# A diffusion backbone's first modulation: float32 products in 32-row strips, and another order of loads and tiles

### What does this kernel compute?

```python
def rmsnorm(x, g):
    xf = x.astype(jnp.float32)
    y = xf * lax.rsqrt(jnp.mean(xf * xf, axis=-1, keepdims=True) + EPS)
    return y.astype(x.dtype) * g

def modulate(h, shift, scale):
    return h * (1 + scale) + shift
...
        mod_x = (jax.nn.silu(c) @ w_ada[l] + b_ada[l])[:, None, :]
        mod_c = (jax.nn.silu(c_ctx) @ w_ada[l] + b_ada[l])[None, None, :]
        sh1x, sc1x, g1x, sh2x, sc2x, g2x = jnp.split(mod_x, 6, axis=-1)
        sh1c, sc1c, g1c, sh2c, sc2c, g2c = jnp.split(mod_c, 6, axis=-1)

        hx = modulate(rmsnorm(x_lat, g_attn[l]), sh1x, sc1x)
        hc = modulate(rmsnorm(x_ctx, g_attn[l]), sh1c, sc1c)
        aqx, akx, avx, bqx, bkx, bvx = split_cols(hx @ w_in[l])
        aqc, akc, avc, bqc, bkc, bvc = split_cols(hc @ w_in[l])
...
```

### Which lines change?

All four groups are multiplied in float32, with a stationary operand of 32 columns instead of 128 (`silu_strip`). Contraction tile k = 4 * half + j goes to the output rows 32j to 32j+31 of one bank, so that four products write four row strips; the four strips are summed when the rows are turned into columns, by a product with two pick columns. The high and low halves of groups 1 and 3 (8 conversions on ScalarE, 8 subtractions on VectorE) are gone. Group 1 is loaded ahead of x, both are multiplied ahead of the stats, and the weights of units 1 to 3 are loaded earlier. TensorE takes the tiles k = 0, 1 of both units, then group 2, then k = 2, 3 of both, then group 3; before, it took group 2, unit 0's four tiles, group 3, and then unit 1's four tiles.

```diff
@@ -39,12 +39,11 @@
 K_STEP = {0: 2, 1: 4}
 FIRST_ADA = 2 * KT
 FIRST_GROUP = 4
-PIECE = 1024
-PIECES = FIRST_GROUP * D // PIECE
-FIRST_FULL = (0, 2)
-FIRST_SPLIT = (1, 3)
 EARLY = KT // 2
-HI_RING = 6
+STRIP = 32
+STRIPS = P // STRIP
+ROW_BANKS = 4, 5
+SUM_BANK, SUM_AT, COL_AT = 7, 256, 288
 ADA_GROUP = 2
 LEAD_MORE = 4
 LEADS_AHEAD = [2, 2, 2, 2, 2, 2]
...
@@ -835,11 +835,8 @@
     sqt = place("sqt", [P, 2, TOK], f32, R_O)
     ht = place("ht", [P, 2, TOK], f32, R_O + 6 * KB)
     ada_first = place("ada_first", [P, FIRST_ADA, D], f32, R_H)
-    first_lo = place("first_lo", [P, FIRST_ADA, D], f32r, R_H)
-    hi_home = [R_QKV + (36 + 4 * i) * KB for i in range(HI_RING // 2)] + [R_O + (12 + 4 * i) * KB for i in range(HI_RING // 2)]
-    first_hi = [place(f"first_hi{i}", [P, PIECE], f32r, hi_home[i]) for i in range(HI_RING)]
-    silu_wide = place("silu_wide", [P, KT, P], f32r, R_QKV + 16 * KB)
-    mod_row = place("mod_row", [4, FIRST_ADA * P], f32, R_QKV + 20 * KB)
+    silu_strip = place("silu_strip", [P, KT, STRIP], f32, R_QKV + 16 * KB)
+    mod_row = place("mod_row", [P, FIRST_ADA * P], f32, R_QKV + 20 * KB)
     ada_b = [place(f"ada_b{i}", [P, D], f32, R_O + (14 + 4 * i) * KB) for i in range(2)]
     ada_junk = place("ada_junk", [P, D], bf16, R_O + 12 * KB)
 
...
@@ -1200,15 +1192,16 @@
                     sp.dma_start(dst[:, half], first_in[g, :, half]).then_inc(first_ada_loaded[2 * g + h], 16)
 
             load_first(0)
+            load_first(1)
             sp.dma_start(x_sb[:, 0:KT // 2, :], x_in[:, 0:KT // 2, :]).then_inc(x_half_loaded, 16)
             sp.dma_start(x_sb[:, KT // 2:KT, :], x_in[:, KT // 2:KT, :]).then_inc(x_loaded, 16)
-            load_first(1)
             load_unit(0, first=True)
+            load_unit(1, first=True)
             for g in range(2, n_first):
                 load_first(g)
-            load_unit(1, first=True)
+            load_unit(2)
             load_c()
-            load_unit(2)
+            load_unit(3)
             sp.dma_start(tabs[:, :, :], tab_in).then_inc(tab_loaded, 16)
 
             lead = FIRST_ADA
@@ -1216,8 +1209,6 @@
                 for j in range(n):
                     load_lead(lead + j)
                 lead += n
-                if c == RING:
-                    load_unit(3)
                 load_unit(c)
             units(RING + len(LEADS_AHEAD), wo_unit(0) + RING + RAW)
 
...
@@ -1435,9 +1426,6 @@
                             if i == 0 and k == SPREAD_AT:
                                 part_spread(2 * l, 1)
                     return
-                for y in units[1:]:
-                    for k in range(EARLY):
-                        first_tile(y, k)
                 for k in range(EARLY, KT):
                     for y in units:
                         first_tile(y, k)
@@ -1753,49 +1741,47 @@
 
             def first_modulation():
 
-                pe.wait_ge(silu_lo_done, 1)
+                pe.wait_ge(silu_strip_done, 1)
                 width = FIRST_GROUP * P
+                k_unit, v_unit = plans[0]["units"][:FIRST_TILES]
+
+                def rows(g, half):
+                    w = ada_first[:, g * FIRST_GROUP:(g + 1) * FIRST_GROUP, :].rearrange("p a k -> p (a k)")
+                    pe.wait_ge(first_ada_loaded[2 * g + half], 16)
+                    if half == 0 and g >= len(ROW_BANKS):
+                        pe.wait_ge(mod_row_copied, g - len(ROW_BANKS) + 1)
+                    for j in range(STRIPS):
+                        k = half * STRIPS + j
+                        mm = nc.tensor.matmul(ps[j * STRIP:(j + 1) * STRIP, ROW_BANKS[g % 2], 0:width], silu_strip[:, k, :],
+                                              w[:, k * width:(k + 1) * width], start=half == 0, stop=half == 1)
+                    if half:
+                        mm.then_inc(first_used, 1)
 
                 def columns(g):
                     pe.wait_ge(mod_row_copied, g + 1)
                     for c in range(g * FIRST_GROUP, (g + 1) * FIRST_GROUP):
-                        mm = nc.tensor.transpose(ps[:, 4, 4 * c:4 * c + 4], mod_row[:, c * P:(c + 1) * P],
-                                                 ident[0:4, 0:4])
+                        mm = nc.tensor.matmul(ps[:, SUM_BANK, COL_AT + 2 * c:COL_AT + 2 * c + 2], mod_row[:, c * P:(c + 1) * P],
+                                              sm[:, S_PICK:S_PICK + 2], start=True, stop=True)
                     mm.then_inc(first_mod_done, 1)
 
-                def full_group(g):
-                    w = ada_first[:, g * FIRST_GROUP:(g + 1) * FIRST_GROUP, :].rearrange("p a k -> p (a k)")
-                    for k in range(KT):
-                        if k % (KT // 2) == 0:
-                            pe.wait_ge(first_ada_loaded[2 * g + 2 * k // KT], 16)
-                        mm = nc.tensor.matmul(ps[:, g, 0:width], silu_wide[:, k, :].bitcast(f32),
-                                              w[:, k * width:(k + 1) * width], start=k == 0, stop=k == KT - 1)
-                    mm.then_inc(first_used, 1)
-
-                def split_piece(g, p):
-                    w = first_lo[:, g * FIRST_GROUP:(g + 1) * FIRST_GROUP, :].rearrange("p a k -> p (a k)")
-                    q = FIRST_SPLIT.index(g) * PIECES + p
-                    pe.wait_ge(first_lo_done, q + 1)
-                    for k in range(p * KT // PIECES, (p + 1) * KT // PIECES):
-                        at = k * width - p * PIECE
-                        nc.tensor.matmul(ps[:, g, 0:width], silu_wide[:, k, :],
-                                         first_hi[q % HI_RING][:, at:at + width], start=k == 0, stop=False)
-                        mm = nc.tensor.matmul(ps[:, g, 0:width], silu_wide[:, k, :],
-                                              w[:, k * width:(k + 1) * width], start=False, stop=k == KT - 1)
-                    mm.then_inc(first_used, 1)
-
-                full_group(0)
+                rows(0, 0)
+                rows(0, 1)
+                rows(1, 0)
+                rows(1, 1)
                 first_norm_stats()
-                for p in range(PIECES):
-                    split_piece(1, p)
                 first_norm_spread()
                 columns(0)
                 columns(1)
-                full_group(2)
-                for k in range(EARLY):
-                    first_tile(plans[0]["units"][0], k)
-                for p in range(PIECES):
-                    split_piece(3, p)
+                for y in (k_unit, v_unit):
+                    for k in range(EARLY // 2):
+                        first_tile(y, k)
+                rows(2, 0)
+                rows(2, 1)
+                for k in range(EARLY // 2, EARLY):
+                    for y in (k_unit, v_unit):
+                        first_tile(y, k)
+                rows(3, 0)
+                rows(3, 1)
                 columns(2)
                 columns(3)
 
@@ -1904,20 +1890,11 @@
                 A(h_hi[:, k, t0:t1], ht[:, k % 2, t0:t1], ACT.Identity,
                   bias=mod[:, g, l * N_ADA + sh + k:l * N_ADA + sh + k + 1]).then_inc(h_hi_done, 1)
 
-            def piece_hi(q):
-
-                g, p = FIRST_SPLIT[q // PIECES], q % PIECES
-                act.wait_ge(first_ada_loaded[2 * g + 2 * p // PIECES], 16)
-                if q >= HI_RING:
-                    act.wait_ge(first_used, 1 + q - HI_RING + 1)
-                w = ada_first[:, g * FIRST_GROUP:(g + 1) * FIRST_GROUP, :].rearrange("p a k -> p (a k)")
-                A(first_hi[q % HI_RING][:, :], w[:, p * PIECE:(p + 1) * PIECE], ACT.Copy).then_inc(first_hi_done, 1)
-
             def copy_row(g):
 
-                act.wait_ge(first_used, (1, 1 + PIECES, 2 + PIECES, 2 + 2 * PIECES)[g])
+                act.wait_ge(first_used, g + 1)
                 width = FIRST_GROUP * P
-                A(mod_row[:, g * width:(g + 1) * width], ps[0:4, g, 0:width], ACT.Copy).then_inc(mod_row_copied, 1)
+                A(mod_row[:, g * width:(g + 1) * width], ps[:, ROW_BANKS[g % 2], 0:width], ACT.Copy).then_inc(mod_row_copied, 1)
 
             def first_norm_hi():
                 sqrt_table()
@@ -1926,37 +1903,25 @@
                     if d == KT // 2:
                         act.wait_ge(x_loaded, 16)
                     square_x(d, 0, 0, TOK, d)
-                piece_hi(0)
-                piece_hi(1)
-                stats_sd(("norm", 0, 0), (5, 0, 0), n_tiles(norms[0]), D)
-                piece_hi(2)
-                piece_hi(3)
+                copy_row(0)
+                stats_sd(("norm", 0, 0), (SUM_BANK, SUM_AT, 0), n_tiles(norms[0]), D)
+                copy_row(1)
                 unit_hi(0)
-                copy_row(0)
-                copy_row(1)
+                unit_hi(1)
                 for k in range(EARLY):
                     for i in range(2):
                         part_hi(0, i, k)
                     if k == EARLY - 2:
-                        piece_hi(4)
-                piece_hi(5)
-                copy_row(2)
-                piece_hi(6)
```

(71 more changed lines are left out.)

### Where does the old version spend its time?

One profiled execution on the slowest core, in us unless ns is written; L12 is line 12 of the kernel. 1 busy time (PEld: TensorE's weight loads), 2 busy tenths in 40 slices (PEclk: granted clock), 3 DMA queues, 4 the chain that ended last, 5 costly groups with the idle time before them and its releaser, 6 DMA issues.

```text
span 1676.5 us, 25959 instructions
## 1 busy us (share of the span) xinstructions
PE 1635.8 (98%) x9530; PEld 1388.5 (83%) x9530; DVE 1100.1 (66%) x1730; ACT 769.0 (46%) x1277; POOL 640.8 (38%) x328
## 2 busy tenths in 40 slices
PE   6999999999999999999999999999999999999997
PEld 4888888778888888888888887888878888888887
DVE  6978777889875575776245775778776753353356
ACT  5656766662443312332133434666664542343243
POOL 0458562310042243333432317765332244444442
PEclk9999999999999999999999999999999999999999
DMA  9511000045132243343334422100113233233232
GB/s 393 205 60 39 26 26 26 26 147 205 51 120 94 101 143 118 116 136 131 122 113 138 151 101 89 39 27 26 39 39 113 76 103 104 95 100 99 90 100 89
DMA packets 44509, 168.24 MB, mean 100 GB/s; under 512 B 4736, under 2 KB 4736, under 8 KB 42496
## 3 DMA queue, kind: packets, MB, share of 16 engines
q1 hardware_dynamic: 41760, 158.08, 28.3%
q10 hardware_dynamic: 2656, 8.91, 1.4%
HBM read 161.73 MB, written 5.24 MB: 100 GB/s over the span
## 4 chain that ended last, share of the span: by engine, by line
PE 73%; DVE 3%; issue 1%; POOL 1%; ACT 1%; DMA 1%; DVEq 0%; SPq 0%; ACTq 0%
PE ps L1412 22%; PE ps L1413 22%; PE ps L1414 22%; PE ps L1544 2%; PE ps L1558 2%; PE ps L1577 1%; PE ps L1578 1%; DVE sqsum L2424 1%; POOL w_lo L1287 0%; POOL p_sb L1334 0%; DMA c_mid<-c_spill_d 0%; DMA w_raw<-w_d 0%; DVE nb L2637 0%; DVE junk_mid L2348 0%; PE ps L1378 0%
## 5 line engine op out<-in xcount | busy, mean ns | idle before, releaser
L1287 POOL TENSOR_TENSOR w_lo<-w_raw,w_hi 128x1024 fp32r<-128x1024 f32 x175 | 443.5, 2537 | 821.8 <-ACT w_hi L1882 786.4
L1412 PE MATMUL ps<-h_both,w_hi 128*128 128x512 f32 (+1 forms) x1592 | 563.1, 354 | 5.9 <-DVE h_both L2459 4.5
L1413 PE MATMUL ps<-h_both,w_hi 128*128 128x512 f32 (+1 forms) x1592 | 554.8, 349 | 0.0
L1414 PE MATMUL ps<-h_both,w_lo 128*128 128x512 f32 (+1 forms) x1592 | 554.2, 348 | 0.0
L1412 PEld LDWEIGHTS ps<-h_both,w_hi 128*128 128x128 f32 x1592 | 301.4, 189 | 51.7 <-issue 10.8
L1414 PEld LDWEIGHTS ps<-h_both,w_lo 128*128 128x128 f32 x1592 | 301.3, 189 | 39.2
L1413 PEld LDWEIGHTS ps<-h_both,w_hi 128*128 128x128 f32 x1592 | 301.8, 190 | 36.2 <-issue 0.2
L1882 ACT ACTIVATE w_hi<-w_raw 128x1024 fp32r<-128x1024 f32 x188 | 198.5, 1056 | 195.1 <-PE ps L1414 169.3
L1412 PE MATMUL ps<-a_hi,w_hi 128*128 128x512 f32 (+1 forms) x552 | 191.6, 347 | 1.2 <-DVE a_lo L2852 1.2
L1413 PE MATMUL ps<-a_lo,w_hi 128*128 128x512 f32 (+1 forms) x552 | 191.3, 347 | 0.0
L1414 PE MATMUL ps<-a_hi,w_lo 128*128 128x512 f32 (+1 forms) x552 | 191.0, 346 | 0.0
(11 more groups left out here) (189 smaller groups left out, 2390.5 us busy)
## 6 DMA issues: line engine op xcount, KB each, us to landing
w_raw<-w_d SPq DMA_DIRECT2D x188, 512.0 KB, 3.5
ada_b<-ada_d SPq DMA_DIRECT2D x56, 512.0 KB, 4.3
ada_first<-first_d SPq DMA_DIRECT2D x8, 1024.0 KB, 19.6
ada_lead<-ada_d SPq DMA_DIRECT2D x12, 512.0 KB, 5.0
ada_mid<-ada_d SPq DMA_DIRECT2D x12, 512.0 KB, 6.1
x_sb<-x_d SPq DMA_DIRECT2D x2, 1536.0 KB, 12.7
x_sb<-x_d ACTq DMA_DIRECT2D x1, 3072.0 KB, 11.9
x_spill_d<-x_sb ACTq DMA_DIRECT2D x1, 2048.0 KB, 7.5
```

Of the source, the lines that this page charges most:

```text
L1287: nc.gpsimd.tensor_tensor(w_lo[:, c % RING, :], w_raw[:, c % RAW, :], w_hi[:, c % RING, :].bitcast(f32), ALU.subtract).then_inc(w_lo_done, 1)
L1412: nc.tensor.matmul(out, lh, rh, start=first, stop=False)
L1413: nc.tensor.matmul(out, lh, rl_, start=False, stop=False)
L1414: return nc.tensor.matmul(out, ll, rh, start=False, stop=last)
```

### What were the times without the change?

| | |
|---|---|
| time, median of 3 runs | 1680.4 us (1680.02 to 1681.14) |
| span of the profiled execution | 1676.5 us |
| PE (TensorE) busy | 1635.8 us, 98% |
| DVE (VectorE) busy | 1100.1 us, 66% |
| ACT (ScalarE) busy | 769.0 us, 46% |
| POOL (GpSimd) busy | 640.8 us, 38% |
| PE busy in 0 to 62 us | about 47 of 62 us |
| mean granted TensorE clock | 0.994 |

### What did the forecast say?

The kernel was taken to end when TensorE ends (PE busy 98% of the span), so early delays pass on almost whole. The terms summed to +2.6 us, and about 1 us more for half clock: 1683.8 us, range 1679.5 to 1688.

### Did it help?

The kernel now needs 0.61% more time.

The changed kernel takes 1690.1 us (median of 4 runs, 1688.34 to 1692.57), beside 1680.66 us for the one before in the same session: a ratio of 1.0061, with a 95% interval of 1.0048 to 1.0074, or 9.4 us more. It is slower, as forecast, but the forecast was 1683.8 us, and the time lies above its range.

A forecast was written before the change was run, and what follows sets the result against it.

The forecast's parts named there:

- The row products get cheap: Row products of a float32 group on TensorE: strips run at once, so 7.13 us falls to a quarter, about 1.8 us.
- x and the stats 5 us later: Loads before the stats: x comes 2.1 MB later, stats move from 22.81 to 27.8 us, spread starts at about 31.1.
- The first tile at the same time as before: First tile of unit 0 on TensorE: ready at about 39.1 us, where it ran at 39.04 before.
- The last group's columns 3.0 us later: Columns of the last group on TensorE: made at 51.8 us instead of 48.75, behind eight tiles, two groups and a copy.
- The addition 0.4 us shorter: Addition after the last group's columns: shorter by 0.4 us; VectorE then makes four more tiles at PE's rate, as before.
- About one us for tiles at half clock: Tiles on TensorE at half clock: about 1 us more, on top of the sum of +2.6 us.
- The way to the other side: Full clock through spread and columns, last columns before 47 us: the kernel then takes 1677.5 us; chance of faster 0.14.

### Why was the prediction right about the direction and wrong about the size?

The main cause of the slowdown is the new order on TensorE: the last two groups of the modulation are multiplied behind and between eight tiles, and nothing is left to do while VectorE and ScalarE work on their columns (the modulation turned over the partitions). TensorE stood idle for 4.98 us there. With the two groups put directly behind the first columns, their columns ahead of the last four early tiles, and all loads as in the change, the kernel took 1679.3 us, a ratio of 1.0002 to the kernel before, where the changed one is at 1.0061. The late x is the second cause, smaller by the traces: with x late and the early tiles of unit 1 (the value unit) behind the last columns again, the ratio was still 1.0034, and with x first as well 1.0007. It makes the chain begin later and mostly at half clock (0.50 in 28 to 34 us), and whether that costs anything depends on the order: in the kernel at 1.0002 x was just as late.

**The row products get cheap: right.** It was said that four strips run at once and a group falls from 7.1 to about 1.8 us. It measured 1.93 us. The gain is 3.7 (7.13 over 1.93), where the quarter estimated from the six products of the earlier trace rows means 4.

**x and the stats 5 us later: right.** Stats moved from 22.81 to 27.81 us, and the spread began at 31.11, where 31.1 was said.

**The first tile at the same time as before: nearly right.** It was put at 39.1 and came at 40.10. Spread and columns took 5.0 us (31.11 to 36.09), not the 3.5 that were allowed. The 3.5 was an estimate: spread and columns took some 2.1 us before, at a clock of 1.00 (30.46 to 32.5 us), and behind the wait of 6.28 us ahead of the stats the clock was 0.50. In the changed kernel that wait was 11.62 us, and the clock was 0.50 from 28 to 34 us, 0.65 in 34 to 35 and 1.00 in 35 to 36. The spread, the norm's factors brought to all partitions, was at half clock and took 2.93 us for 1.50, nearly twice as long, and the columns have a new form: 0.12 us for a record at full clock against 0.08 before, with weights of 128 rows (192 ns to load) instead of 4 (136 ns).

**The last group's columns 3.0 us later: this is the step that failed.** The sum was eight tiles (8.4), two groups (3.5) and a copy (0.7), that is 12.6 us from the first tile. By the trace, the last columns end 17.1 us after it, so they came 8.1 us later than before instead of 3.0. The missing 5.1 us are: the start, 1.0 late; the first four tiles mostly at half clock (0.50 in 40 to 44 us), 6.57 us instead of 4.2; the column products themselves, 1.95 us where the sum had the copy and 0.4 of columns as before, 0.8 more; and 0.9 of small waits and of switches between tiles and groups. The four early tiles of unit 1 and the second group in front of the last one were rightly seen as the reason.

**The addition 0.4 us shorter: wrong in sign.** The addition itself got shorter, but it began 0.9 us after the columns (0.04 before), since VectorE made the low half of unit 2 first. From the end of the columns to the fifth tile it is 4.98 us, where it was 4.64: 0.3 more and not 0.4 less.

**About one us for tiles at half clock: the term was too small.** The forecast named the wait in front of the fifth tile but gave it no price in clock. After a wait of 4.98 us the clock was 0.50 (60 to 65 us), its first product took 0.80 us instead of 0.50, and the eight tiles 10.15 us instead of 8.73, which is 1.4 alone; the first four tiles lost 2.0 more, which went into the step above. These three misses, 5.1, 0.7 and 0.4 us, are the whole distance from the forecast's 3.6 us (2.6 and 1) to the 9.8 us by which the mixing came later.

What half clock costs in all was measured with products that nothing reads in the waits, and else the changed kernel: the mixing started 6.1 us earlier, and the kernel took 1682.15 us (ratio 1.0015). On this serial chain the stages at half clock add up: stats 1.2 us, spread 1.3, the first four tiles 2.0, the last eight 1.0, and some of the columns. The stats ran at half clock before too, so at most 4.9 of these us are the change's. Of the whole kernel that is little, 6.1 of 1686 us or 0.4%; but the part that the change brought, at most 4.9 us, is half of all that it cost.

**The way to the other side: did not come.** It needed full clock through spread and columns, and the last columns before 47 us. With the waits filled, and the clock at 1.00 from the row products on, the last columns ended at 52.1 us, so the clock alone would not have done it; the order would have had to change.

What the two changes did apart: with x ahead of group 1 again, the ratio was 1.0041; with unit 1's early tiles behind the last columns again, 1.0034; with both, 1.0007 (0.9997 to 1.0016). That last kernel has the cheap strips and little of the new order (the second last group behind two tiles, the earlier loads of units 1 to 3), and its time cannot be told from the one before. So the 6 us of TensorE work and the 10 us of VectorE work that the strips save had no worth here: waits for `h_lo` took their place, since x and the norm come when they come.

Open: how the loss divides between order and late x. By the ratios the order is worth 4.5 us with x late and 5.7 with x first, and the late x 3.4 us with the new order and 4.5 with the old one; each of these carries some three us of noise. By the start of the mixing in the traces it is 4.6 and 5.8 us for the order, 2.2 and 3.4 for x. The order is the larger in both, but the two act on one chain, and no single split is given.

### What carries over to other kernels?

When work on an engine gets cheaper, look for the wait in which it can run, and not for more work to put in front of it: with x late in both kernels, the same two groups cost 9 us behind the tiles and nothing that the runs show in the 4 us wait ahead of them. Independent work (here four tiles of the second unit) is worth most right behind the step whose result must go through two other engines, as a filling. And here the clock was 0.50 behind a wait of TensorE of 11.62 us and behind one of 4.98, and the spread took 2.93 us for 1.50: where the rows of a kernel show such a clock behind a wait, a forecast should charge it to each stage that the change puts there, from the rows at that clock, less what the kernel before pays already.

### What did the runs show of the hardware?

The clock fell at very different times after TensorE went quiet. In the kernel before it was 1.00 in 16 to 21 us and fell between 21 and 22 us, 4.5 to 5.5 us after the last product ended at 16.5:

```profile
21.00:22.00 1.00, 0.00 (x0) 0.00 (x0) 0.90 (x2) 1.00 (x2) 0.00 (x0) 0.71 0.91 381
```

In the changed kernel it fell between 58 and 59 us, less than 2 us after the last product at 57.2, where column products with two moving columns each had gone ahead. It did so at 16 to 18 us too, again less than 2 us after the last product (16.2), and there products with 512 moving columns, with short waits between them, had gone ahead:

```profile
16.00:18.00 2.00, 0.19 (x4) 0.00 (x0) 0.00 (x0) 0.00 (x0) 0.00 (x0) 0.91 0.97 399
...
56.00:58.00 2.00, 1.21 (x11) 1.13 (x11) 1.02 (x1) 0.95 (x1) 0.00 (x0) 1.00 0.00 0
58.00:59.00 1.00, 0.00 (x0) 0.00 (x0) 0.79 (x7) 0.00 (x0) 0.00 (x0) 0.79 0.00 0
```

So the two-column products are not needed for an early fall; what makes the difference was not tested.

Eight float32 products into the four 32-row strips of one bank (sixteen records of 0.60 us) took 1.93 us at a clock of 1.00, 3.7 times less than the 7.13 us with 128 columns of weights, although only two of the 32 columns in a strip carry data. Behind the stats in the kernel with x first the same took 3.64 us, with records of 1.06 us, as long as the 1.06 us that they took at a clock of 0.50 in the kernel with groups 2 and 3 ahead (37 to 39.5 us). The windows of the kernel with x first give 1.00 for that stretch all the same, so the half clock there is read from the lengths of the records:

```profile
26.00:30.00 4.00, 4.00 (x19) 1.14 (x12) 0.19 (x1) 0.67 (x3) 0.00 (x0) 1.00 1.01 420
```
